# A fused decoder step on eight cores: w_uv split into the latents' place, the rotary key computed right behind the latents, and VectorE making nearly all low parts of the QKV stage

### Which function is being tuned?

```python
def mla_project(x, pos, w_dq, g_q, w_uq, w_dkv, g_kv):        # layer 0, x already normed
    c_q = rmsnorm(x @ w_dq, g_q)                               # 1024 -> 384
    q = (c_q @ w_uq).reshape(B, T, MLA_HEADS, MLA_NOPE + MLA_ROPE)
    q_nope, q_pe = q[..., :MLA_NOPE], rope(q[..., MLA_NOPE:], pos)
    kv_a = x @ w_dkv                                           # 1024 -> 256 latents + 32 rotary key
    c_kv = rmsnorm(kv_a[..., :MLA_KV_LORA], g_kv)
    k_pe = rope(kv_a[..., None, MLA_KV_LORA:], pos)[:, :, 0]
    return q_nope, q_pe, c_kv, k_pe
...
    v = jnp.einsum("bsc,chv->bshv", c_kv, w_uv)                # mla_prompt
...
def dil_prompt(x, w_qkv, w_o):                                 # layer 1
    qkv = (x @ w_qkv).reshape(B, S, len(DIL_GROUPS), 3, DIL_HEADS, DIL_HEAD_DIM)
```

### Which lines change?

Before, chunk 3 (the last 128 columns of the queries' weights) went to slot 0 and w_uv to slot 1, so w_uv waited for the rotary key's products. Now chunk 3 goes to the upper half of slot 1, beside the rotary key's weights, with nothing to wait for, and w_uv goes to slot 0, behind the latents' products; pairs follow in slots 1, 0, 1, .... TensorE computes the whole rotary key right behind the latents, in PSUM place 2, where before it computed half of it in place 0 (once VectorE had taken that), then the sums of squares, then the rest. VectorE takes the latents ahead of its last addition of squares, and multiplies the rotary key by its table ahead of the two means. ScalarE splits three chunks ahead of the latents' squares and the fourth behind them. In the QKV stage VectorE makes the low parts of both chunks of every key and value part, but for the first chunk of the first keys, which stays on GpSimd.

```diff
-        SLOT = [0, 1, 4] + two(MLP0)[0:MLP0 - 3] + four(32) + [None if part_ == 0 else 1 - c for p_, c in CHUNK_OF for part_ in QKV[p_][1:]] + [None] * 2
+        SLOT = [0, 1, 4, 1, 0] + two(MLP0)[1:MLP0 - 4] + four(32) + [None if part_ == 0 else 1 - c for p_, c in CHUNK_OF for part_ in QKV[p_][1:]] + [None] * 2
...
+        BEFORE[3] = -1
+
+        VECTOR_LOW = [OUT0 + 2, OUT0 + 3] + list(range(MLP0 + 5, QKV0, 2)) + [QKV0 + 2 * p_ + c for p_, (gi, part_) in enumerate(QKV) for c in range(2) if part_ and p_ + c > FIRST_KEYS]
-        VECTOR_LOW = [OUT0 + 2, OUT0 + 3] + list(range(MLP0 + 5, QKV0, 2)) + [QKV0 + 2 * p_ + 1 for p_, (gi, part_) in enumerate(QKV) if part_]
...
         def narrow(slot, raw):
-            return [(lambda hl: weights(slot)[:, hl, 0:KC * P], wraw[:, raw, 0:KC * P])]
+            return [(lambda hl: weights(slot)[:, hl, KC * P:], wraw[:, raw, 0:KC * P])]
...
             slot = w_begin()
             hi, lo = wparts(slot, 0, KC, P)
-            pe.wait_ge(tile_taken, 1)
-            whole(0, lambda k: hi[:, k, :], lambda k: lo[:, k, :], h_all, range(4), ALL, stop=False)
+            z_end(whole(z_begin(), lambda k: hi[:, k, :], lambda k: lo[:, k, :], h_all, range(KC), ALL))
+            w_end()
+            u = z_begin()
             pe.wait_ge(ones_made, 1)
             pe.wait_ge(x_added, DT - 1)
             for a, c in ALL:
-                ins = pe.matmul(ps[:, 4 + a, 0:HALF], ones[:], rstd[:, c], start=True, stop=True)
+                ins = pe.matmul(ps[:, 2 * u + a, 0:HALF], ones[:], rstd[:, c], start=True, stop=True)
             z_end(ins)
-            norm_sum(3, [sq[:, 0, :], sq[:, 1, :]], ALL)
-            z_end(whole(0, lambda k: hi[:, k, :], lambda k: lo[:, k, :], h_all, range(4, 8), ALL, start=False))
+            norm_sum(z_begin(), [sq[:, 0, :], sq[:, 1, :]], ALL)
+            linear(KC, 2, MC, h_query, QUERIES)
+            slot = w_begin()
+            hi, lo = wparts(slot, KC * P, KC, P)
+            z_end(whole(z_begin(), lambda k: hi[:, k, :], lambda k: lo[:, k, :], h_query, range(KC), QUERIES))
             w_end()
-            linear(KC, 2, MC, h_query, QUERIES)
-            linear(KC, 1, P, h_query, QUERIES)
...
-            x_add(DT - 1)
 
             for f in range(2):
                 u = z_take()
                 free(dve.tensor_copy(halves(ckvT[:, f, :]), zt(u)))
+            x_add(DT - 1)
+            dve.wait_ge(rope_in, 16)
+            u = z_take()
+            dve.tensor_tensor(halves(rt[64:96, 0, :]), ps[96:128, 2 * u:2 * u + 2, 0:HALF], halves(rope[96:128, :]), ALU.mult)
+            free_link(dve.tensor_tensor(halves(rt[64:96, 1, :]), ps[64:96, 2 * u:2 * u + 2, 0:HALF], halves(rope[64:96, :]), ALU.mult))
             x_kv, y, small, mean = (tmp[:, i, :] for i in range(4))
...
             dve.tensor_copy(ptf[:], pti[:]).then_inc(pages_ready, 1)
-            dve.wait_ge(rope_in, 16)
-            u = z_take()
-            dve.tensor_tensor(halves(rt[64:96, 0, :]), ps[96:128, 2 * u:2 * u + 2, 0:HALF], halves(rope[96:128, :]), ALU.mult)
-            free_link(dve.tensor_tensor(halves(rt[64:96, 1, :]), ps[64:96, 2 * u:2 * u + 2, 0:HALF], halves(rope[64:96, :]), ALU.mult))
...
                 if kind == "chunk":
-                    if QKV0 + 2 * p_ + 1 in VECTOR_LOW and c == 0:
-                        chunk_lo(QKV0 + 2 * p_ + 1)
+                    if QKV0 + 2 * p_ + c + 1 in VECTOR_LOW:
+                        chunk_lo(QKV0 + 2 * p_ + c + 1)
...
             split_w()
             split_w()
+            split_w()
             for f in range(2):
                 act.wait_ge(tile_taken, f + 1)
                 act.activation(sq[:, f, :], ckvT[:, f, :], ACT.Square).then_inc(squares_ready, 1)
             split_w()
             root(rstd[:], tmp[:, 3, :])
             root(root_kv, tmp[:, 0, :])
-            split_w()
```

### What did one profiled run look like?

The page is one execution under the profiler, slowest core; times in us unless marked ns, Lnnn a source line. Parts: engine busy times, 40 slices in busy tenths (PEclk is TensorE's granted clock), DMA queues, the critical chain, the costliest instruction groups (busy, mean ns, idle before and its releaser), DMA issues.

```text
span 739.6 us, 11311 instructions; the slowest of 8 cores (725.7 to 739.6 us)
## 1 busy us (share of the span) xinstructions
PE 684.5 (93%) x4615; PEld 615.0 (83%) x4615; DVE 422.3 (57%) x670; ACT 312.7 (42%) x511; POOL 240.3 (32%) x207
## 2 busy tenths in 40 slices
PE   5789999997799999999999999987979988999996
PEld 5777777774569999999999999987979976888884
DVE  5586665563754765432354544354243765799983
ACT  5333455653614534422334343132131216797761
POOL 0671322304140899724356732032223200000000
PEclk9899999999799999999999999999998999999999
DMA  8502201045241469998576344056453539899940
GB/s 242 188 1 70 61 31 32 31 178 184 82 171 56 170 220 258 248 246 256 180 236 209 115 171 134 38 163 252 170 205 118 178 141 352 294 319 348 345 183 29
DMA packets 23678, 127.68 MB, mean 173 GB/s; under 512 B 3818, under 2 KB 4979, under 8 KB 11130
## 3 DMA queue, kind: packets, MB, share of 16 engines
q1 hardware_dynamic: 22858, 122.24, 50.6%
q0 software_dynamic: 768, 4.72, 1.9%
HBM read 123.19 MB, written 14.75 MB: 187 GB/s over the span
## 4 chain that ended last, share of the span: by engine, by line
PE 80%; DVE 8%; DMA 5%; ACT 3%; issue 2%; POOL 2%; another core or an unknown queue 0%; SPq 0%; DVEq 0%; ACTq 0%
PE ps L487 16%; PE ps L491 15%; PE ps L488 15%; PE ps L719 4%; PE ps L1105 4%; PE ps L1141 4%; DMA wraw<-in_w_qkv 4%; PE ps L499 2%; PE ps L733 2%; PE ps L765 2%; PE ps L1109 2%; PE ps L1146 2%; POOL whl L2221 2%; PE ps L701 1%; DMA xT<-in_xT 1%
## 5 line engine op out<-in xcount | busy, mean ns | idle before, releaser
L2221 POOL TENSOR_TENSOR whl<-wraw,whl 128x512 fp32r<-128x512 f32 (+3 forms) x109 | 126.4, 1192 | 189.0 <-ACT whl L1902 189.0
L1902 ACT ACTIVATE whl<-wraw 128x2048 fp32r<-128x2048 f32 (+3 forms) x69 | 75.3, 1135 | 107.8 <-PE ps L491 56.2
L487 PE MATMUL ps<-hA,whl 128*128 128x260 f32 (+2 forms) x328 | 100.0, 305 | 13.8 <-POOL whl L2221 8.2
L488 PE MATMUL ps<-hA,whl 128*128 128x260 f32 (+2 forms) x328 | 98.8, 302 | 0.0
L491 PE MATMUL ps<-hA,whl 128*128 128x260 f32 (+2 forms) x328 | 97.5, 302 | 0.0
L487 PEld LDWEIGHTS ps<-hA,whl 128*128 128x128 f32 x328 | 64.8, 198 | 14.7 <-POOL whl L2221 8.6
L488 PEld LDWEIGHTS ps<-hA,whl 128*128 128x128 f32 x328 | 64.8, 198 | 0.0
L491 PEld LDWEIGHTS ps<-hA,whl 128*128 128x128 f32 x328 | 64.1, 198 | 0.0
L2221 POOL TENSOR_TENSOR whlB<-wraw,whlB 128x512 fp32r<-128x512 f32 x36 | 48.7, 1386 | 42.4 <-ACT whlB L1902 42.4
L2221 POOL TENSOR_TENSOR uT<-tmp,uT 128x324 fp32r<-128x324 f32 x32 | 39.7, 1256 | 19.9 <-ACT uT L1918 19.9
L1918 ACT ACTIVATE uT<-tmp 128x324 fp32r<-128x324 f32 x32 | 15.2, 475 | 72.3 <-DVE tmp L1384 72.3
(11 more groups left out here) (353 smaller groups left out, 1755.9 us busy)
## 6 DMA issues: line engine op xcount, KB each, us to landing
wraw<-in_w_up SPq DMA_DIRECT2D x20, 1024.0 KB, 6.8
wraw<-in_w_down SPq DMA_DIRECT2D x20, 1024.0 KB, 8.2
wraw<-in_w_qkv SPq DMA_DIRECT2D x18, 1024.0 KB, 6.8
out_ds<-in_state SPq DMA_DIRECT2D x18, 512.0 KB, 10.0
tail_w<-in_w_up SPq DMA_DIRECT2D x6, 1024.0 KB, 9.4
tail_h<-in_w_up SPq DMA_DIRECT2D x6, 1024.0 KB, 13.3
tail_h<-in_w_down SPq DMA_DIRECT2D x6, 1024.0 KB, 11.2
tail_w<-in_w_down SPq DMA_DIRECT2D x6, 1024.0 KB, 10.3
```

The costliest lines, as they stand in the source:

```text
L487: pe.matmul(ps[:, 2 * u + a, 0:w], hi(k), rhs(k, 0)[:, c], start=first, stop=False)
L488: pe.matmul(ps[:, 2 * u + a, 0:w], hi(k), rhs(k, 1)[:, c], start=False, stop=False)
L1902: ins = act.activation(dst(0), src, ACT.Copy)
L2221: ins = pool.tensor_tensor(dst[..., c], src[..., c], hi[..., c].bitcast(F32), ALU.subtract)
```

### What were the times without the change?

| | before |
|---|---|
| time, median of 3 (us) | 739.85 (739.22 to 748.24) |
| the profiled execution (us) | 741.4, span 739.6, cores 725.7 to 739.6 |
| TensorE busy | 684.5 us, 93% |
| VectorE, ScalarE, GpSimd busy | 422.3, 312.7 and 240.3 us |
| chain that ended last | PE 80%, DVE 8%, DMA 5%, ACT 3% |
| granted clock of core 1 in 20 to 40 us | 0.83 |
| granted clock of core 1 in 550 to 560 us, PE busy 4.56 us | 0.76 |

### What was predicted before the run?

Prediction: the chain runs through TensorE, broken by short waits for other engines. 4.5 (first stage) + 7.4 (QKV waits) + 1 (clock) = 12.9 us, taken as 11: 729 us, between 723 and 736.

### Faster or slower?

New time over old: 0.9897, so faster.

The change took 733.81 us (median of 5, 729.25 to 734.64), against 739.84 us before (median of 5, 739.22 to 748.24). The medians differ by 6.0 us (0.8%), where the prediction had 11. Some executions of any kernel here fall into a slower state, with a lower granted clock on the cores of one die; without them the ratio is 0.9897, with a 95% interval of 0.9866 to 0.9929, so faster by 1.0%.

A forecast was written before the change was run, and what follows sets the result against it.

The forecast's parts named there:

- QKV term: QKV stage: TensorE's two waits for GpSimd's low parts, 8.2 us, would lose 7.4 us, plus 1 us of clock.
- 7.4 us of waits: QKV stage: with low parts on VectorE, the short wait loses 2.6 of 2.8 us, the long one 4.8 of 5.4.
- 1 us of clock: QKV stage: a shorter stop of TensorE may spare some low clock, 0.76 between 550 and 560 us; counted 1 us.
- the forecast 11: Whole kernel: expected gain of 11 us, to 729 us, taken from a sum of 12.9 us.
- The discount of 2 us for other cores: Whole kernel: 12.9 us lowered to 11, as other cores may have smaller waits and later loads may give some back.
- w_uv "split earlier": First stage: GpSimd should be quiet during VectorE's chain over roots and scaled latents, removing most of 2.9 us of TensorE waits.
- The 2.8 us ahead of the rotary key: First stage: TensorE's wait for VectorE to take the latents goes, as the rotary key gets a free PSUM place.
- 4.5 counted: First stage: 4.5 us gained of 5.7 us of TensorE waits ahead of rotary key, values and query parts.
- a word on later loads: After the changed stages: later loads may give some of the gain back; no separate size given.
- The strongest way to the other side: QKV stage: VectorE's added low parts delay finished tiles and rows about 2 us, ten times: 745 us; no separate chance.

### Why the range held the time, and where the reasoning missed

**The main cause.** The kernel is 6 us faster by the medians (1.0% by the ratio), in the main because two low parts of the QKV stage are made by VectorE in 2.2 us, where TensorE had waited for GpSimd, which took 4.9 and 7.1 us for them on core 1. The stretch from the first query product of the QKV stage to the first biased head (the QKV stretch) fell from a mean of 114.4 to 107.8 us. With the QKV part alone it took 108.6 us, and with only these two chunks moved 108.0 us, against 111.5 us in a kernel that had the rest of the change without it. Over all profiles it took 112.9 us with GpSimd and 108.3 us with VectorE, so the part is worth 4.6 us by all of them and 6.6 us in the pair that was timed. Of the 6.6 us, 4.4 are idle time of TensorE (8.3 to 3.9 us a core, from span less busy time), and the other 2.2 us lie in products, at a mean granted clock of 0.97 before and 0.99 after; of the 4.6 us, 3.4 and 1.1. On core 1 before, two stretches (their length, then busy us of TensorE, its weight loads, VectorE, ScalarE and GpSimd, then the granted clock, the share of DMA and GB/s):

```profile
549.00:556.00 7.00, 1.93 (x17) 1.72 (x15) 2.72 (x2) 2.09 (x2) 6.75 (x4) 0.94 0.16 67
556.00:562.00 6.00, 5.63 (x26) 5.63 (x27) 0.03 (x1) 0.00 (x0) 0.31 (x1) 0.50 0.77 289
```

TensorE was busy for 1.93 of the first 7 us, and then ran 6 us at a granted clock of 0.50, the lower of its two levels (1.2 GHz). The Trainium skill, "TensorE: Matmul & The Clock Gate", Part 1 on the clock gate, says that an idle TensorE falls to half rate, and the trace agrees: 5 us of standing in these 7, and then 0.50.

**The mechanism of the QKV term was right, and its size was for one core.** The forecast counted 7.4 us of waits and 1 us of clock, read from core 1, the slowest. Core 1's stretch fell by 12.1 us (120.7 to 108.6), which is more: 7.5 us of waits for low parts, a wait of 1.8 us for a load that the forecast didn't count, and 2.7 us in products instead of 1. But before the change the waits for GpSimd were 1.8 to 8.2 us by core, mean 4.8, and core 1 had the most, so the mean core fell by 6.6. On core 1 the low part stood directly behind a load on the chain, so the wait hangs on when that load lands; that this is why the cores differ is likely and wasn't tried.

The slowest core afterwards was core 3, whose stretch had held only 1.8 us of these waits and fell by 3.9 us (110.8 to 106.9). It still ended 6.8 us later than before (732.5 for 725.7), mostly by 5.4 us between the first score and the first residual and 3.0 us at the end. These stretches differ between cores without an edit: the first of them took 145.8 to 155.7 us in the one profile of the change. Core 1 itself went from 739.6 to 729.0 us, close to the forecast 11, but by other terms: 4.8 us in the first stage and 12.1 here, with 1.7 us given back in the MLP and 4.7 us in those two stretches. The discount of 2 us for other cores was too small.

**The first stage was over-counted: the step that failed is that w_uv "split earlier" would leave GpSimd quiet and shorten VectorE's chain over the roots and the scaled latents.** The 2.8 us ahead of the rotary key did go on core 1, but over the eight cores that wait had a mean of 1.6 us. And w_uv's slot had stopped being its gate, and its load took over. It landed at 31.9 us on core 1. ScalarE stood for it, copied it until 33.8 and took the roots only then, 3 us late by the mean of the cores. GpSimd made its low part until 39.9 us, beside VectorE's steps on the root, so two of these took 1.68 us each, as before, where they took 0.7 us in a kernel with the roots ahead of the split. Then GpSimd waited 2.1 us for the latents' high part, and TensorE's wait for their low part grew from 0.7 us to between 1.7 and 4.8 us. Up to the first score the change showed 2.0 us less, of 4.5 counted, and the old order itself spreads as much: three profiles of it gave 71.4, 73.9 and 75.6 us, four of the new one with w_uv loaded late 71.1 to 71.9, so its true size is uncertain. With w_uv loaded ahead of the tables it was 69.4 us, 2.5 us under the change and 1.8 us or more under all four, and this wait was gone. Taking the roots ahead of w_uv's split moved the start of the values by nothing that shows (12.8 and 12.6 us behind the mean): VectorE's chain began 3 us sooner, but w_uv was split 1.4 us later, and GpSimd's low part of it became the limit.

**What the forecast left out: the new slots reach into the MLP.** It put nothing there, beyond a word on later loads. The first stage's swap turned the parity of slots 0 and 1 for all later chunks up to the MLP. The first MLP chunk to return to slot 1 was freed one chunk earlier, and ScalarE split it amid the norm of the MLP. GpSimd then ran beside VectorE's last three low parts, which took 4.56 us in place of 1.48, and TensorE waited 1.4 us. This made the stretch from the first residual behind the output projection to the first QKV product (the MLP stretch) 255.8 us where it had been 254.1. It shows in every profile that has the new slots without a bound, and with one bound on that split it was 254.1 us on all cores again. The Trainium skill, "GPSIMD Engine Reference", Specifications, says that GpSimd's memory interfaces are shared with VectorE and contend with VectorE's instructions that read two tensors from SBUF. These low parts do that, and the trace agrees: 0.56 us alone and 1.58 us beside GpSimd for one of them.

**The strongest way to the other side did not come.** It held that the added low parts on VectorE would hold back finished tiles by 2 us, ten times. TensorE's waits for VectorE's taking of queries, values and keys stayed at 2.7, 2.5 and 0.5 us on core 1 with all five parts moved.

So the time came out as 6.6 us of the QKV stage, 2.0 us at the start, 1.7 us given back in the MLP and nothing clear elsewhere, for the mean core; the forecast's 729 us lies below the 733.81 us measured, by the smaller waits of the other cores, the late load of w_uv and the early split. All three made the gain smaller than counted, and the range, down to a gain of 4 us, was wide enough for them.

### What carries over to other kernels?

Price a wait on every core, not on the slowest: what is worth 12 us on one can be worth 4 on the next, and the slowest core changes, also by stretches that the change hardly touches. When a slot is freed earlier, ask what gates its next user now (here the load), and which engine stands in program order for that user (here ScalarE, with the roots behind it), and when slots are handed out in turn, follow the turn to the end of the pattern: a shift at the start frees a chunk elsewhere at another moment. Move only the low parts that the consumer waits for: here two of five did all of it.

### What did the runs show of the hardware?

- VectorE's low part of 128x324, reading two tensors, took 0.56 us alone and 1.58 us beside GpSimd; three took 1.48 us and 4.56 us. In w_uv's time GpSimd likewise stretched VectorE's 128x516 product of two tensors from 0.70 to 1.68 us.
- The MLP stretch with the new slots was 255.7 to 255.9 us on 31 of 32 cores in four profiles (257.1 on the other), and 254.0 to 254.2 us on the 32 cores without them or with the bound, while the first stage and the QKV stage with GpSimd's low parts differed by several us between cores of one run. A fixed step of order shows in one profile; a step that hangs on a load needs many cores to be sized.
- With VectorE making two or all five of the low parts in question, the QKV stretch lay within 106.3 and 110.0 us on 48 cores, and with GpSimd's within 107.7 and 120.7 us on 16: the kernels with waits for GpSimd also spread more.
- The last stretch, from the last biased head on, took 120.7 to 125.2 us on most cores and up to 138.2 us on some in the experiments' runs, at a granted clock of 0.79 to 0.84 in 620 to 741 us on one such core. No kernel's edit goes with it, and its cause was not tried.
